# GLU groups of 384, 384 and 288 tokens placed between the steps of the memory attention

### Which function is being tuned?

```python
    y = jax.nn.gelu(y.reshape(b, t, D_SSM))                    # D_SSM = 512
    a, g = jnp.split(y @ w_glu.astype(f32), 2, axis=-1)        # w_glu: 512 x 1024
    out = a * jax.nn.sigmoid(g)
...
    s = jnp.einsum('bthd,bmhd->bhtm', q, k) * (MEM_HEAD_DIM ** -0.5)   # 4 heads of 128, 256 memory tokens
    p = jax.nn.softmax(s, axis=-1)
    o = jnp.einsum('bhtm,bmhd->bthd', p, v)
...
    mix = jnp.concatenate([o_a * jax.nn.silu(gate_a), o_s * jax.nn.silu(gate_s), o_m * jax.nn.silu(gate_m)], axis=-1)
    y = x + mix @ w_out
```

### What was edited?

The tokens are cut into 384, 384 and 288 columns instead of 512, 512 and 32. Groups 0 and 1 run first, group 2 after the transposes of keys and values, and one of groups 3 to 11 in each turn of the attention's loop, between the transposes of the weights and the product with the values. Group 1 uses banks 0 and 1, the others banks 2 and 3; the scores have banks 0 and 1 alone. The transposed weights have one buffer instead of two, which lies over the memory keys, and the weights and the transposed memory keys get rooms that no GLU operand uses. The loop has nine turns instead of ten. ScalarE takes one sigmoid and four exponentials in each turn.

```diff
--- before.py
+++ after.py
@@ -31,7 +31,7 @@
 TOK = SEQ + NS
 QT = SEQ // P
 PIECES = [(TOK // 3 * n, TOK // 3) for n in range(3)]
-HALVES = [(0, 512), (512, 512), (SEQ, NS)]
+THIRDS = [(0, 384), (384, 384), (768, 256 + NS)]
 LATE = (TOK - TOPK) // 2
 LATE_PIECES = [(TOPK + LATE * n, LATE) for n in range(2)]
 QI_CHUNKS = range(1, 9)
@@ -1271,13 +1271,14 @@
         vT = v["v_or_q"][:].rearrange("p (g n) -> p g n", g=N_KV)
         q_t, kmq, q_loaded = v["v_or_q"], v["kmq"], v["q_loaded"]
         qmT = sb("qmT", [P, 4, TOK])
-        sg = sb("sg", [P, 2, 512])
-        ag = sb("ag", [P, 512])
+        sg = sb("sg", [P, 2, 384])
+        ag = sb("ag", [P, 384])
         mem_kv = sb("mem_kv", [P, 2, 2, D_MEM])
-        mkT = yT[:, 0, 0:4 * N_MEM].rearrange("p (h n) -> p h n", h=4)
-
-        pm = w_glu[:, 0:2, :].rearrange("p b (h n) -> p b h n", h=4)
-        pmT = w_glu[:, 2:4, :].rearrange("p b (k h n) -> p b k h n", k=2, h=4)
+        mkT_flat = v["y_room"][:, KT * TOK:KT * TOK + 4 * N_MEM]
+        mkT = mkT_flat.rearrange("p (h n) -> p h n", h=4)
+
+        pm = v["k_room"][:].rearrange("p (b h n) -> p b h n", b=2, h=4)
+        pmT = mem_kv[:, 0, :, :].rearrange("p k (h n) -> p k h n", h=4)
         nmx = sb("nmx_c", [P, QT, 4])
         nb = sb("nb_c", [P, QT, 4])
         rs = sb("rs_c", [P, QT, 4])
@@ -1294,6 +1295,11 @@
         o_mm, o_used = sem("o_mm_c"), sem("o_used_c")
         SCALE = HEAD_DIM ** -0.5
         GLU = [(c, n) for c in range(4) for n in range(3)]
+        GLU_FIRST = 3
+
+        def glu_bank(i):
+
+            return 0 if i == 1 else 2
 
         def pair(col):
 
@@ -1353,18 +1359,54 @@
 
         @block.tensor
         def _(pe):
-            pe.wait_ge(glu_loaded, 48)
-            for i, (c, n) in enumerate(GLU):
-                t0, w = HALVES[n]
+            def glu(i):
+
+                c, n = GLU[i]
+                t0, w = THIRDS[n]
                 if (c, n) == (1, 0):
                     pe.wait_ge(glu_rest, 32)
                 if i >= 2:
-                    pe.wait_ge(glu_used, i - 1)
+                    pe.wait_ge(glu_used, i)
                 for a in range(2):
                     for k in range(4):
-                        last = nc.tensor.matmul(ps[:, 2 * (i % 2) + a, 0:w], w_glu[:, k, a * D_SSM + c * P:a * D_SSM + (c + 1) * P],
+                        last = nc.tensor.matmul(ps[:, glu_bank(i) + a, 0:w], w_glu[:, k, a * D_SSM + c * P:a * D_SSM + (c + 1) * P],
                                                 yT[:, k, t0:t0 + w], start=(k == 0), stop=(k == 3))
                 last.then_inc(glu_mm, 1)
+
+            def logits(s):
+
+                if s:
+                    pe.wait_ge(exp_done, 4 * s)
+                for h in range(N_MEM_HEADS):
+                    last = nc.tensor.matmul(ps[:, h // 2, (h % 2) * N_MEM:(h % 2 + 1) * N_MEM],
+                                            qmT[:, h, s * P:(s + 1) * P], mkT[:, h, :], start=True, stop=True)
+                last.then_inc(s_mm, 1)
+
+            def turn(u):
+
+                pe.wait_ge(p_ready, u + 1)
+                for k in range(2):
+                    if u >= 1:
+                        pe.wait_ge(p_copied[k], u)
+                    for h in range(N_MEM_HEADS):
+                        last = nc.tensor.transpose(ps[:, 4 + k, h * P:(h + 1) * P], pm[:, u % 2, h, k * P:(k + 1) * P], ident[:])
+                    last.then_inc(p_turned, 1)
+
+            def values(u):
+
+                for k in range(2):
+                    pe.wait_ge(p_copied[k], u + 1)
+                if u >= 2:
+                    pe.wait_ge(o_used, u - 1)
+                for h in range(N_MEM_HEADS):
+                    for k in range(2):
+                        last = nc.tensor.matmul(ps[:, 6 + u % 2, h * P:(h + 1) * P], mem_kv[:, 1, k, h * P:(h + 1) * P],
+                                                pmT[:, k, h, :], start=(k == 0), stop=(k == 1))
+                last.then_inc(o_mm, 1)
+
+            pe.wait_ge(glu_loaded, 48)
+            glu(0)
+            glu(1)
             pe.wait_ge(kv_loaded, 32)
             for t in range(QT + 1):
                 n = P if t < QT else NS
@@ -1373,6 +1415,7 @@
                 for a, src in enumerate((kT, kT, vT, vT)):
                     last = nc.tensor.transpose(ps[0:n, 4 + t % 2, a * P:(a + 1) * P], src[:, a % 2, t * P:t * P + n], ident[:])
                 last.then_inc(kv_turned, 1)
+            glu(2)
             pe.wait_ge(mem_loaded, 64)
             for h in range(N_MEM_HEADS):
                 for k in range(2):
@@ -1380,106 +1423,99 @@
                                                mem_kv[:, 0, k, h * P:(h + 1) * P], ident[:])
             last.then_inc(mk_turned, 1)
             pe.wait_ge(mk_copied, 1)
-            pe.wait_ge(glu_used, len(GLU))
             pe.wait_ge(kv_copied, QT + 1)
-            for s in range(QT + 2):
+            for s in range(QT + 1):
                 if s < QT:
-
-                    if s >= 2:
-                        pe.wait_ge(exp_done, 4 * (s - 1))
-                    for h in range(N_MEM_HEADS):
-                        last = nc.tensor.matmul(ps[:, 2 * (s % 2) + h // 2, (h % 2) * N_MEM:(h % 2 + 1) * N_MEM],
-                                                qmT[:, h, s * P:(s + 1) * P], mkT[:, h, :], start=True, stop=True)
-                    last.then_inc(s_mm, 1)
-                if s >= 2:
-                    u = s - 2
-                    for k in range(2):
-                        pe.wait_ge(p_copied[k], u + 1)
-                    if u >= 2:
-                        pe.wait_ge(o_used, u - 1)
-                    for h in range(N_MEM_HEADS):
-                        for k in range(2):
-                            last = nc.tensor.matmul(ps[:, 6 + u % 2, h * P:(h + 1) * P], mem_kv[:, 1, k, h * P:(h + 1) * P],
-                                                    pmT[:, u % 2, k, h, :], start=(k == 0), stop=(k == 1))
-                    last.then_inc(o_mm, 1)
-                if 1 <= s <= QT:
-                    u = s - 1
-                    pe.wait_ge(p_ready, u + 1)
-                    for k in range(2):
-                        if u >= 1:
-                            pe.wait_ge(p_copied[k], u)
-                        for h in range(N_MEM_HEADS):
-                            last = nc.tensor.transpose(ps[:, 4 + k, h * P:(h + 1) * P], pm[:, u % 2, h, k * P:(k + 1) * P], ident[:])
-                        last.then_inc(p_turned, 1)
+                    logits(s)
+                if s:
+                    turn(s - 1)
+                glu(GLU_FIRST + s)
+                if s:
+                    values(s - 1)
 
         @block.scalar
         def _(act):
-            for i, (c, n) in enumerate(GLU):
-                w = HALVES[n][1]
+            def gate(i):
+
+                w = THIRDS[GLU[i][1]][1]
                 act.wait_ge(glu_mm, i + 1)
                 if i >= 2:
                     act.wait_ge(glu_used, i - 1)
-                nc.scalar.activation(sg[:, i % 2, 0:w], ps[:, 2 * (i % 2) + 1, 0:w], ACT.Sigmoid).then_inc(glu_sig, 1)
+                nc.scalar.activation(sg[:, i % 2, 0:w], ps[:, glu_bank(i) + 1, 0:w], ACT.Sigmoid).then_inc(glu_sig, 1)
+
+            gate(0)
+            gate(1)
             for t in range(QT + 1):
                 n = P if t < QT else NS
                 act.wait_ge(kv_turned, t + 1)
                 nc.scalar.activation(kv_tok[0:n, t, :], ps[0:n, 4 + t % 2, :], ACT.Copy).then_inc(kv_copied, 1)
+            gate(2)
             act.wait_ge(mk_turned, 1)
-            nc.scalar.activation(yT[:, 0, 0:4 * N_MEM], ps[:, 6:8, :].rearrange("p a n -> p (a n)"), ACT.Copy).then_inc(mk_copied, 1)
+            nc.scalar.activation(mkT_flat, ps[:, 6:8, :].rearrange("p a n -> p (a n)"), ACT.Copy).then_inc(mk_copied, 1)
             for s in range(QT + 1):
+                if s >= 1:
+                    u = s - 1
+                    act.wait_ge(p_turned, 2 * u + 1)
+                    if u:
+                        act.wait_ge(o_mm, u)
+                    nc.scalar.activation(pmT[:, 0, :, :].rearrange("p h n -> p (h n)"), ps[:, 4, :], ACT.Copy).then_inc(p_copied[0], 1)
                 if s < QT:
                     act.wait_ge(nb_ready, s + 1)
                     if s >= 2:
                         act.wait_ge(p_turned, 2 * (s - 1))
                     for h in range(N_MEM_HEADS):
-                        nc.scalar.activation(pm[:, s % 2, h, :], ps[:, 2 * (s % 2) + h // 2, (h % 2) * N_MEM:(h % 2 + 1) * N_MEM],
+                        nc.scalar.activation(pm[:, s % 2, h, :], ps[:, h // 2, (h % 2) * N_MEM:(h % 2 + 1) * N_MEM],
                                              ACT.Exp, bias=nb[:, s, h:h + 1], scale=SCALE, accum_out=rs[:, s, h:h + 1]).then_inc(exp_done, 1)
-                if s >= 1:
-                    u = s - 1
-                    act.wait_ge(p_turned, 2 * u + 1)
-                    if u >= 2:
-                        act.wait_ge(o_mm, u - 1)
```

(59 more changed lines are left out.)

### What did one profiled run look like?

How to read it: one execution, slowest core, us unless ns; L and a number is a source line. 1 busy time by engine, 2 the same in 40 slices (tenths; PEclk the granted TensorE clock), 3 DMA queues, 4 the chain that set the end, 5 groups by cost and what they waited for, 6 DMA issues and landing times. The chain is left out here.

```text
span 1959.2 us, 30925 instructions
## 1 busy us (share of the span) xinstructions
PE 1803.4 (92%) x12569; PEld 1218.5 (62%) x12569; DVE 1022.4 (52%) x1933; ACT 807.8 (41%) x1371; POOL 327.4 (17%) x225
## 2 busy tenths in 40 slices
PE   6979999999999999999999979769897769999997
PEld 4555555556666666666666645645443458888886
DVE  5544126558977767687774602545444462222226
ACT  5454457763434334443333301534332454333331
POOL 3012220110211111121111100154004150000000
PEclk9979999999999999999999989989998779999999
DMA  9422221112232222222322054222216522222224
GB/s 336 131 87 65 71 65 45 55 56 66 73 98 77 73 77 76 78 73 78 98 73 77 38 217 169 66 57 60 61 34 182 173 87 66 67 66 67 66 88 178
DMA packets 192143, 179.82 MB, mean 92 GB/s; under 512 B 30658, under 2 KB 171618, under 8 KB 189250
## 3 DMA queue, kind: packets, MB, share of 16 engines
q1 hardware_dynamic: 171794, 137.15, 23.0%
q10 hardware_dynamic: 14640, 22.96, 3.2%
q0 software_dynamic: 5568, 17.72, 2.8%
HBM read 143.59 MB, written 34.20 MB: 91 GB/s over the span
## 5 line engine op out<-in xcount | busy, mean ns | idle before, releaser
L665 PE MATMUL ps<-h,w 128*128 128x352 f16 (+2 forms) x6096 | 948.2, 316 | 6.6 <-POOL w L945 6.1
L665 PEld LDWEIGHTS ps<-h,w 128*128 128x128 f16 (+1 forms) x6096 | 597.3, 99 | 340.5 <-issue 15.5
L945 POOL TENSOR_TENSOR w<-wb,w 128x2048 f16<-128x2048 f32 (+1 forms) x45 | 186.7, 4148 | 845.4 <-ACT w L797 845.4
L2278 PE MATMUL ps<-w_f,m 128*128 128x256 f16 x2784 | 306.3, 273 | 4.3 <-DVE y_room L2345 2.9
L2278 PEld LDWEIGHTS ps<-w_f,m 128*128 128x128 f16 x2784 | 271.8, 98 | 37.3 <-issue 6.1
L1147 DVE MAX8 m<-score 128x8 f32<-128x1024 f32 (+2 forms) x192 | 171.6, 894 | 5.7
L1148 DVE MATCH_REPLACE8 score<-m,score 128x1024 f32<-128x1024 f32 (+2 forms) x192 | 168.1, 876 | 0.0
L805 ACT ACTIVATE zst<-ps,unit 128x352 f32<-128x352 f32 (+1 forms) x88 | 50.0, 583 | 252.7 <-PE ps L665 228.6
L2360 DVE SCALAR_TENSOR_TENSOR y_room<-ps,unit_f,x_f 128x256 f32 (+1 forms) x64 | 30.6, 484 | 234.3 <-PE ps L2278 194.4
L1139 DVE SCALAR_TENSOR_TENSOR score<-room,wis,score 128x1024 f32<-128x1024 f32 (+5 forms) x90 | 92.7, 1030 | 78.5 <-ACT room L867 73.3
L793 ACT ACTIVATE wb<-wb,unit 128x2048 f32<-128x2048 f32 (+1 forms) x45 | 89.5, 1988 | 91.7 <-DVE unit L962 91.7
(11 more groups left out here) (416 smaller groups left out, 1821.7 us busy)
## 6 DMA issues: line engine op xcount, KB each, us to landing
wb<-in_w_in_dram SPq DMA_DIRECT2D x44, 1024.0 KB, 5.2
z_scratch<-zst ACTq DMA_DIRECT2D x32, 528.0 KB, 2.6
score<-in_w_out_dram SPq DMA_DIRECT2D x8, 2048.0 KB, 11.0
y_room<-z_scratch SPq DMA_DIRECT2D x8, 1056.0 KB, 17.8
x_in<-in_x_prompt_dram SPq DMA_DIRECT2D x8, 1024.0 KB, 6.8
w_kv<-in_w_mem_kv_dram POOLq DMA_DIRECT2D x16, 512.0 KB, 5.0
x_f<-in_x_prompt_dram SPq DMA_DIRECT2D x8, 1024.0 KB, 5.3
out_y_p_dram<-y_room SPq DMA_DIRECT2D x8, 1024.0 KB, 3.9
```

The costliest lines, as they stand in the source:

```text
L665: last = nc.tensor.matmul(ps[0:m, n, 0:w], w16[:, b, pw_, k, 0:m], h16[:, ph, k, t0:t0 + w], start=(k == 0 and i == 0), stop=(k == KT - 1 ...
L945: nc.gpsimd.tensor_tensor(w16[:, b, 1, :, 0:w], wb[:, b, :, 0:w], w16[:, b, 0, :, 0:w], ALU.subtract).then_inc(w_split, 1)
L2278: last = nc.tensor.matmul(ps[:, bank(b, t), 0:SLAB], m16[:, mp, k, t * P:(t + 1) * P], w16[:, b, wp, k, :], start=(k == 0 and j == 0), sto ...
```

### How fast was the old version?

| | |
|---|---|
| median of 3 runs | 1962.56 us (1958.87 to 1962.86) |
| the profiled execution | 1960.87 us, span 1959.2 us |
| TensorE busy | 1803.4 us, 92% of the span |
| VectorE, ScalarE, GpSimd busy | 1022.4, 807.8, 327.4 us |
| first GLU product (line 1365) | at 1157.94 us of the span |
| first transpose of the keys (line 1374) | at 1221.92 us |
| first logits of the memory attention (line 1391) | at 1229.88 us |
| first product of the next stage (line 1661) | at 1281.48 us |
| load of the values into `v_or_q` (line 1317) | issued at 1157.14 us |

### What happened to the run time?

New time over old: 0.9900, so faster.

| | before | after |
|---|---|---|
| median, us | 1961.19 (1958.87 to 1962.86, 4 runs) | 1943.13 (1938.76 to 1945.77, 4 runs) |
| profiled execution: span, us | 1959.2 | 1937.2 |
| first GLU product to first product of the next stage, us | 1157.94 to 1281.48: 123.54 | 1153.99 to 1259.97: 105.98 |
| of these, from the first logits on | 51.60 | 79.09 |
| from there to the end of the span | 677.7 | 677.2 |

The ratio after to before is 0.9900, with an interval of 0.9874 to 0.9926. The medians are 18.1 us apart, and the changed stage is 17.6 us shorter in the profiles; what follows it takes as long as before. The spans are 22 us apart because the stage also began 4 us earlier in the profile after, which shows the fastest of its four executions. The code ahead of it is the same.

A forecast was written before the change was run, and what follows sets the result against it. TensorE was taken to bound each new step, 1.9 + 1.1 + 5.1 + 1.95, near 10 us; a loop of about 83 us would end near 1269 instead of 1281.5, 12 us less: 1950.5 us, between 1945 and 1957.

The forecast's parts named there:

- TensorE's waits in the memory attention are filled: Memory attention: GLU work fills TensorE's waits of about 1 us in each 5.68 us step; the change's main effect.
- equal groups: GLU: 1056 columns in three near-equal groups cost about 59.6 us by the wide rate, some 5 us less.
- a step is bound by TensorE: New loop: TensorE's work sets a step, near 10 us, or 8.8 with the short group; softmax and table loads hidden.
- the strongest case for the other side: New loop: serial ScalarE and VectorE chain with both table loads, 11.8 us a step, giving 1968 us; slower had chance 0.04.
- The normalised weights, forecast about 8 us into a step: New loop: the softmax chain ends about 8 us into a step, needed only 2 us into the next, so hidden.
- The wait for keys and values: Before the loop: transposes of keys and values wait for the values' load, landing near 1173, and end at 1179.
- the loop's sum: Attention loop: 7 + 5 x 10.1 + 2 x 8.8 + 8, about 83 us, ending near 1269 instead of 1281.5.
- The GLU's terms of 5.1 and 3.85 us: GLU groups: one of 384 columns takes about 5.1 us, one of 288 about 3.85.
- its 59.6 us: Whole GLU: 1056 columns in three near-equal groups at the wide products' rate.
- From the first GLU product to the first logits: Start of the stage: two groups, transposes, third group and memory keys bring first logits from 1157.9 to 1185.5.

### Why the prediction had the direction right and the size too small

The prediction was 1950.5 us, between 1945 and 1957, a gain of 12 us; the measured median is 1943.13, 18.1 us below that of before and outside the range.

**The main cause, as forecast: TensorE's waits in the memory attention are filled.** Before, TensorE was idle for 12.8 of the attention's 51.6 us, waiting for maxima, exponentials and normalised weights of the same tokens, while the GLU had kept it full just before. With nine of the twelve GLU groups inside the loop it is idle for 1.1 of 79.1 us. The stage from the first GLU product to the first product of the next stage, 123.5 us before, took 117.0 us with the equal groups all in front of the old loop (kernel 1955.2 us), and 106.0 us with nine of them inside the new loop (1943.1 us). So the filling brings 11.1 of the 17.6 us, net of what the new loop costs by itself: with that loop and all groups in front of it the stage took 122.5 us, 16.5 more than with nine inside, and the kernel 1958.5 us. Its attention ran for 54.65 us against 50.18 in the old loop; about 1.4 us of this difference are clock (last section).

**The smaller part: equal groups.** That groups of 384, 384 and 288 columns save about 5 us of the GLU against 512, 512 and 32 was right: with the split alone, all groups in front, the GLU took 58.94 instead of 63.98 us and the kernel 1955.2 instead of 1962.3. With the old groups in the new loop a group of 32 columns took 1.7 us from start to start, though it has a sixteenth of the columns of one that took 6.9. In the loop the new split still saves 3.1 us of stage. The remaining 1.4 of the 17.6 us were not in the forecast: they are a fall of the clock in the attention of before (last section).

**That a step is bound by TensorE** was right, and the strongest case for the other side, a serial chain through ScalarE and VectorE with two table loads in each step, did not come about. The normalised weights, forecast about 8 us into a step, were ready after 7.7. With groups of 512 and 32 columns in the same places of the loop the steps took 11.36 and 6.26 us, following TensorE's work; only the short one waited at its end, about 0.16 us, for the last exponential. With a copy in place of the sigmoid, which takes away the loop's sixteen table loads of 1.28 us, the loop took 79.10 us as against 79.09. The Trainium skill, page "ScalarE: Activation LUTs", section "Table sets: the hidden batching unit", advises doing all calls of one set before switching. Here the alternation costs ScalarE's time only, because TensorE has a GLU group to work on meanwhile; the 79.10 and 79.09 us show it.

**The wait for keys and values** was right: forecast 15.1 us after the first GLU product, measured 15.0.

**The step that failed is the loop's sum.** A step was put at 1.9 + 1.1 + 5.1 + 1.95, near 10 us (10.1 in the total), and 8.8 with the short group. The logits, transposes and values stood in it at the durations on the rows of before, and these reach past the start of the next group when TensorE does not wait. The starts are 1.73, 0.87, 5.16 and 1.79 us apart, 9.55 us a step, and 8.27 with the short group. The GLU's terms of 5.1 and 3.85 us were near the measured 5.16 and 3.88, but they did not come from the rate that the prediction gave for all the GLU: its 59.6 us would make them 5.4 and 4.1. The rows of before already showed the overlap: logits of 1.89 us began at 1256.65 and the next product at 1258.38, 1.73 later. The Trainium skill, page "TensorE: Matmul & The Clock Gate", section "Step-by-step: what each phase is for", says of single products that the drain of one overlaps the fill of the next. The trace agrees in its distances, with 0.16 us of overlap behind the logits; that this overlap is the drain is not shown, as the ends are modelled. Five long steps lose 2.75 us by this, two short ones 1.1 and the last turn 0.2: the loop took 79.1 us where 83 had been added up.

**The remainder is small.** From the first GLU product to the first logits 27.6 us were forecast and 26.9 measured. With the 4.0 us of the loop and 0.4 of rounding (the loop's end was written as 1269 where the terms gave 1268.6) that is the difference between the 12.5 us that the sum gave for the stage and the 17.6 measured. The forecast started from a median of 1962.56 us: less 17.6 that is 1945.0, the edge of the range. The last 1.9 us to the measured 1943.13 are within the spread of the runs: a fourth run moved the median of before to 1961.19, and the medians differ by 0.5 us more than the stages. The range was drawn around a sum that erred to one side: each step carried the same overlap of about 0.2 us three times, behind the logits, the transposes and the values.

### What carries over to other kernels?

Where one stage keeps TensorE full and the next makes it wait for other engines, put pieces of the first into the steps of the second; where TensorE's step then gets as long as the other engines' chain of one step, table loads and single buffers can cost nothing, as here, where TensorE waited only for 1.1 us, at the loop's end. For a stretch in which TensorE does not wait, add up distances from start to start, not durations. Pieces of equal length are better than long ones with a short remainder: a group of 32 columns has the same 16 weight loads as one of 512, and with the old groups in the new loop they were busy for 1.86 of its 1.87 us.

### What did the runs show of the hardware that was not expected?

TensorE's granted clock fell in the attention of before, and not in that of the split alone, though TensorE had waited 3.6 us for the first normalised weights in both. It fell also in the kernel that had the new loop with all GLU groups in front, after a wait of 3.9 us for the exponentials. The ends of the waits in the two timelines in which it fell, of before and of the new loop without GLU:

```profile
1237.23 1.97 PE L1412 MATMUL ps<-ident,w_glu_sb 128*128 128x128 f32 x8 [3.63 <-DVE w_glu_sb L1472]
```

```profile
1227.69 3.14 PE L1381 MATMUL ps<-y_room,qmT 128*128 128x256 f32 x8 [3.89 <-ACT k_room L1465]
```

Windows of the kernel before from its wait on, then of the kernel with the split alone, then of the new loop without GLU:

```profile
1234.00:1238.00 4.00, 0.77 (x4) 0.77 (x5) 2.43 (x4) 3.53 (x16) 0.00 (x0) 0.85 1.04 334
1238.00:1242.00 4.00, 4.00 (x21) 3.62 (x20) 1.16 (x2) 0.60 (x1) 0.00 (x0) 0.72 0.79 264
```

```profile
1226.00:1230.00 4.00, 0.42 (x4) 0.43 (x5) 2.78 (x5) 3.75 (x16) 0.06 (x1) 1.00 1.03 330
1230.00:1234.00 4.00, 4.00 (x31) 3.78 (x28) 2.19 (x5) 0.70 (x2) 0.00 (x0) 1.00 0.84 276
```

```profile
1228.00:1231.00 3.00, 3.00 (x10) 2.33 (x9) 1.23 (x2) 0.00 (x0) 0.00 (x0) 0.56 1.05 351
```

In the first, part of the stretch ran at the lower level of 1.2 GHz: the transposes took 1.97 instead of 1.09 us and the logits 2.50 instead of 1.89, and the step 7.12 instead of 5.68 us. So 1.4 us of the 17.6 are clock and not order. In the third the logits took 3.14 instead of 1.89 us and the step, from its logits to the next, 7.28 instead of 5.92: about 1.4 us again. The loop with the GLU inside has no such wait and runs at 1.00. Each kernel has one profile here, so how often the clock falls in that place stays open.

A change of tables cost 1.3 us and no more where nothing else held ScalarE. In one step of the kernel after, a copy on ScalarE ends at 1208.65, the load runs from 1208.67 to 1209.95, and the first exponential starts at 1209.96. The Trainium skill, page "ScalarE: Activation LUTs", section "What ACT_TABLE_LOAD costs", gives about 1283 ns for the load, which the trace shows too, and about 1380 ns more for a drain, for which no gap is seen here.
